# First stage of a two-block transformer kernel: the norm and the products of the first three weight tiles are made slice by slice, and six of sixteen modulation dots move to TensorE

### What does this kernel compute?

```python
c_act = jax.nn.silu(c)
for l in range(DEPTH):                       # DEPTH = 2
    mod = (c_act @ w_ada[l] + b_ada[l])[:, None, :]
    sh0, sc0, g0, sh1, sc1, g1, sh2, sc2, g2 = jnp.split(mod, N_MOD, axis=-1)
    h = _rmsnorm(x, norm_g[l, 0]) * (1.0 + sc0) + sh0
    x = x + 0.5 * g0 * _swiglu(h, ffn_w_gate[l, 0], ffn_w_up[l, 0], ffn_w_down[l, 0])
    ...                                      # token mix, second feed-forward part
# then a second block: token mix, and a feed-forward part that gathers rows of u_tab and v_tab by index
```

### What was edited?

The separate first stage is taken out, and a block `first_products` runs in its place, inside `ffn` of the first layer. It orders the loads anew (the first two scale rows, then `x`, then rows in the order in which slices need them). Six of the eight shift rows come in another layout and are multiplied on TensorE (`found`, eight matmuls of one column each); ten dots stay on VectorE. The norm's sum chain keeps its form. Once the root is there, ScalarE rounds three weight tiles, GpSimd makes their rests, and then, slice by slice, VectorE scales `x`, ScalarE makes shift, gain and the rounded input, GpSimd makes its rest, and TensorE multiplies it with all three tiles (`trio`). Tile 3 is split in this block too, and tiles 4 and 5 are loaded. `ffn` then goes on with tile 3. 

```diff
@@ first_modulation is taken out; first_products is put in @@
-def first_modulation(nc, T):
...
+ON_PE = 6
+TRIO = 3
+
+
+def first_products(nc, T, wrow, own, hh, hl, u, prod, ps, psD):
+
+    third, fourth, sq, xr = own
+    SLOTS = xr.shape[1]
+    M = T.sems.take(nc, "first", "lc_c lc_col lc_silu lc_const lc_x*2 lc_par lc_rest m_row*16 m_dot m_ch m_pre m_pd m_sg m_bg "
+                            "n_sq n_sum n_root n_rstd n_xr n_v n_hi n_lo w_in*6 w_hi w_lo")
+    raws = [T.wraw[:, 0], T.wraw[:, 1], third[:, :], fourth[:, :]]
+    shift, gain, above = T.mod[:, 0:8], T.gain[:, 0:8], T.mod[:, 8:16]
+    scale_at = lambda k: KD + k
+    bank = lambda b: (psD[:, 0], psD[:, 1], ps[:, TRIO])[b % 3]
+    dot_order = [scale_at(0), scale_at(1), 6, 7] + [scale_at(k) for k in range(2, KD)]
+    with nc.Block() as block:
+        @block.sync
+        def _(sp):
+            def row(b):
+                src = T.d["adap"][b] if b < ON_PE else T.d["ada"][0, b // 2][:, b % 2]
+                sp.dma_start(wrow[:, b], src).then_inc(M["m_row"][b], 16)
+
+            def weights(n):
+                sp.dma_start(raws[n], T.d["wts"][n]).then_inc(M["w_in"][n], 16)
+
+            def x(a):
+                sp.dma_start(T.xT[:, 4 * a:4 * a + 4], T.d["xT"][:, 4 * a:4 * a + 4]).then_inc(M["lc_x"][a], 16)
+
+            sp.dma_start(T.ccol[:, :], T.d["ccol"]).then_inc(M["lc_col"], 16)
+            sp.dma_start(T.crow[:, :], T.d["c"]).then_inc(M["lc_c"], 16)
+            row(scale_at(0))
+            row(scale_at(1))
+            x(0)
+            row(6)
+            sp.dma_start(T.const[:, :], T.d["const"]).then_inc(M["lc_const"], 16)
+            sp.dma_start(T.par[:, 0:P_LNG], T.d["par"][0][:, 0:P_LNG]).then_inc(M["lc_par"], 16)
+            x(1)
+            row(0)
+            weights(0)
+            row(7)
+            weights(1)
+            row(1)
+            weights(2)
+            for k in range(2, KD):
+                row(scale_at(k))
+                if k < ON_PE:
+                    row(k)
+                if k == 4:
+                    weights(3)
+            for n in (4, 5):
+                sp.wait_ge(M["w_lo"], n - 3)
+                sp.dma_start(T.wraw[:, n - 4], T.d["wts"][n]).then_inc(M["w_in"][n], 16)
+            sp.dma_start(T.par[:, P_LNG:], T.d["par"][0][:, P_LNG:]).then_inc(M["lc_rest"], 16)
+            sp.dma_start(T.q1[:, :], T.d["q1"]).then_inc(M["lc_rest"], 16)
+            for n in (4, 5):
+                sp.wait_ge(M["w_in"][n], 16)
+            sp.wait_ge(M["lc_rest"], 32)
+
+        @block.scalar
+        def _(act):
+            act.wait_ge(M["lc_col"], 16)
+            nc.scalar.activation(T.ccol[:, :], T.ccol[:, :], ACT.Silu).then_inc(M["lc_silu"], 1)
+            act.wait_ge(M["lc_c"], 16)
+            nc.scalar.activation(T.crow[:, :], T.crow[:, :], ACT.Silu).then_inc(M["lc_silu"], 1)
+            act.wait_ge(M["m_ch"], 3)
+            nc.scalar.activation(T.eps[:, 12:13], T.eps[:, 0:1], ACT.Sqrt).then_inc(M["m_pre"], 1)
+            for k in range(KD):
+                act.wait_ge(M["lc_x"][k // 4], 16)
+                if k >= 2:
+                    act.wait_ge(M["n_sum"], k - 1)
+                nc.scalar.activation(sq[:, k % 2], T.xT[:, k], ACT.Square).then_inc(M["n_sq"], 1)
+            act.wait_ge(M["n_sum"], KD)
+            nc.scalar.activation(T.root[:, :], T.psN[:, 0:TT], ACT.Sqrt, bias=T.eps[:, 0:1]).then_inc(M["n_root"], 1)
+
+            def round_weights(n):
+                act.wait_ge(M["w_in"][n], 16)
+                nc.scalar.activation(T.whi[:, n], raws[n], ACT.Copy).then_inc(M["w_hi"], 1)
+
+            for n in range(TRIO):
+                round_weights(n)
+            act.wait_ge(M["lc_par"], 16)
+            act.wait_ge(M["m_bg"], 1)
+            for k in range(KD):
+                if k == 5:
+                    round_weights(3)
+                if k < ON_PE:
+                    act.wait_ge(M["m_pd"], k + 1)
+                    found = bank(k)[:, k:k + 1]
+                else:
+                    act.wait_ge(M["m_dot"], dot_order.index(k) + 2)
+                    found = T.raw[:, k:k + 1]
+                nc.scalar.activation(shift[:, k:k + 1], found, ACT.Identity,
+                                     bias=T.par[:, P_BADA + k:P_BADA + k + 1]).then_inc(M["m_sg"], 1)
+                at = scale_at(k)
+                act.wait_ge(M["m_dot"], dot_order.index(at) + 2)
+                nc.scalar.activation(gain[:, k:k + 1], T.raw[:, at:at + 1], ACT.Identity,
+                                     scale=T.par[:, P_NG + k:P_NG + k + 1], bias=above[:, k:k + 1]).then_inc(M["m_sg"], 1)
+                act.wait_ge(M["m_sg"], 2 * k + 2)
+                act.wait_ge(M["n_xr"], k + 1)
+                nc.scalar.activation(hh[:, k], xr[:, k % SLOTS], ACT.Identity, scale=gain[:, k:k + 1],
+                                     bias=shift[:, k:k + 1]).then_inc(M["n_hi"], 1)
+
+        @block.gpsimd
+        def _(pool):
+            def rest(n):
+                pool.wait_ge(M["w_hi"], n + 1)
+                nc.gpsimd.tensor_tensor(T.wlo[:, n], raws[n], T.whi[:, n].bitcast(F32), ALU.subtract).then_inc(M["w_lo"], 1)
+
+            for n in range(TRIO):
+                rest(n)
+            for k in range(KD):
+                pool.wait_ge(M["n_hi"], k + 1)
+                pool.wait_ge(M["n_v"], k + 1)
+                nc.gpsimd.tensor_tensor(hl[:, k], u[:, k % 2], hh[:, k].bitcast(F32), ALU.subtract).then_inc(M["n_lo"], 1)
+                if k == 5:
+                    rest(3)
+
+        @block.tensor
+        def _(pe):
+            def found(b):
+                pe.wait_ge(M["m_row"][b], 16)
+                if b >= 3:
+                    pe.wait_ge(M["m_sg"], 2 * (b - 3) + 1)
+                for c in range(KD):
+                    mm = nc.tensor.matmul(bank(b)[:, b:b + 1], wrow[:, b, c * P:(c + 1) * P], T.ccol[:, c:c + 1],
+                                          start=c == 0, stop=c == KD - 1, skip_group_check=True)
+                mm.then_inc(M["m_pd"], 1)
+
+            def trio(k):
+                w = slice(k * P, (k + 1) * P)
+                pe.wait_ge(M["n_hi"], k + 1)
+                for j in range(TRIO):
+                    nc.tensor.matmul(ps[:, j], T.whi[:, j, w], hh[:, k], start=k == 0, stop=False)
+                    nc.tensor.matmul(ps[:, j], T.wlo[:, j, w], hh[:, k], start=False, stop=False)
+                pe.wait_ge(M["n_lo"], k + 1)
+                for j in range(TRIO):
+                    nc.tensor.matmul(ps[:, j], T.whi[:, j, w], hl[:, k], start=False, stop=k == KD - 1)
+
+            pe.wait_ge(M["lc_const"], 16)
+            keep_busy(nc, T, pe, psD[:, 1], 4)
+            for k in range(KD):
+                pe.wait_ge(M["n_sq"], k + 1)
+                token_sums(nc, T, T.psN, sq[:, k % 2], k == 0, k == KD - 1).then_inc(M["n_sum"], 1)
+                keep_busy(nc, T, pe, psD[:, 1], 1, 256)
+            pe.wait_ge(M["lc_silu"], 1)
+            found(0)
+            spread(nc, T, pe, M["n_rstd"], T.psN).then_inc(M["n_rstd"], 1)
+            found(1)
+            pe.wait_ge(M["w_lo"], TRIO)
+            for k in range(KD):
+                if k + 2 < ON_PE:
+                    found(k + 2)
+                trio(k)
+
+        @block.vector
+        def _(dve):
+            link = Chain(dve, M["m_ch"])
+            link.add(nc.vector.memset(T.eps[:, 0:1], EPS))
+            link.add(nc.vector.memset(T.eps[:, 1:2], LN_EPS))
+            link(nc.vector.memset(T.zero[:, :], 0.0))
+            dve.wait_ge(M["lc_silu"], 2)
+            dve.sem_inc(M["m_dot"], 1)
+
+            def dot(d):
+                b = dot_order[d]
+                dve.wait_ge(M["m_row"][b], 16)
+                mod_dot(nc, T, dve, M, wrow[:, b], prod, T.raw[:, b:b + 1], d)
+
+            def scaled(k):
+                if k >= SLOTS:
+                    dve.wait_ge(M["n_hi"], k - SLOTS + 1)
+                    dve.wait_ge(M["n_v"], k - SLOTS + 1)
+                nc.vector.tensor_tensor(xr[:, k % SLOTS], T.xT[:, k], T.psN[:, :], ALU.mult).then_inc(M["n_xr"], 1)
+
+            def moved(k):
+                dve.wait_ge(M["m_sg"], 2 * k + 2)
+                dve.wait_ge(M["n_xr"], k + 1)
+                if k >= 2:
+                    dve.wait_ge(M["n_lo"], k - 1)
+                nc.vector.tensor_scalar(u[:, k % 2], xr[:, k % SLOTS], gain[:, k:k + 1], shift[:, k:k + 1], ALU.mult,
+                                        ALU.add).then_inc(M["n_v"], 1)
+
+            for d in range(3):
+                dot(d)
+            dve.wait_ge(M["lc_par"], 16)
+            nc.vector.scalar_tensor_tensor(above, T.par[:, P_BADA + 8:P_BADA + 16], 1.0, T.par[:, P_NG:P_NG + 8], ALU.add,
+                                           ALU.mult).then_inc(M["m_bg"], 1)
+            dve.wait_ge(M["n_root"], 1)
+            widen(nc, T, dve, M["n_rstd"])
+            dot(3)
+            dve.wait_ge(M["n_rstd"], 4)
+            for k in range(2):
+                scaled(k)
```

(91 more changed lines are left out.)

### What did one profiled run look like?

How to read it: one execution, slowest core, us unless ns; L and a number is a source line. 1 busy time by engine, 2 the same in 40 slices (tenths; PEclk the granted TensorE clock), 3 DMA queues, 4 the chain that set the end, 5 groups by cost and what they waited for, 6 DMA issues and landing times. The chain is left out here.

```text
span 3688.9 us, 42867 instructions
## 1 busy us (share of the span) xinstructions
PE 3412.1 (92%) x14072; PEld 2357.5 (64%) x14072; DVE 2136.9 (58%) x4134; ACT 1320.3 (36%) x2721; POOL 1702.1 (46%) x1088
## 2 busy tenths in 40 slices
PE   8999999999999999999999999999878777877877
PEld 6888876788888888866888876755433333333332
DVE  5645557443326546566333046788878768767664
ACT  3332326443324332245433233444333233223322
POOL 2545532444455546423544533455545544444552
PEclk9999999999999999999999999999989998998999
DMA  6536430133445445300233331399999999999999
GB/s 250 190 114 239 155 103 2 47 98 95 158 142 188 159 160 211 138 29 13 91 97 97 103 98 46 140 409 421 421 412 422 422 422 421 422 422 414 422 422 378
DMA packets 140782, 829.41 MB, mean 225 GB/s; under 512 B 15704, under 2 KB 16864, under 8 KB 64352
## 3 DMA queue, kind: packets, MB, share of 16 engines
q0 software_dynamic: 73728, 536.90, 35.0%
q1 hardware_dynamic: 66912, 290.73, 22.9%
HBM read 825.48 MB, written 2.10 MB: 224 GB/s over the span
## 5 line engine op out<-in xcount | busy, mean ns | idle before, releaser
L282 POOL TENSOR_TENSOR wlo<-wraw,whi 128x1024 fp32r<-128x1024 f32 x344 | 872.8, 2542 | 1099.7 <-ACT whi L278 1099.5
L278 ACT ACTIVATE whi<-wraw 128x1024 fp32r<-128x1024 f32 x344 | 363.6, 1058 | 657.6 <-DMA wraw<-in_wts 385.4
L289 PE MATMUL f_ps<-f_hh,whi 128*128 128x512 f32 x1344 | 522.8, 389 | 0.0
L290 PE MATMUL f_ps<-f_hl,whi 128*128 128x512 f32 x1344 | 522.8, 389 | 0.0
L291 PE MATMUL f_ps<-f_hh,wlo 128*128 128x512 f32 x1344 | 522.8, 389 | 0.0
L598 DVE TENSOR_TENSOR f_a<-f_sg,f_ps 128x512 f32<-128x512 f32 x88 | 60.5, 688 | 504.7 <-PE f_ps L291 489.8
L2228 POOL DMA_INDIRECT g_own<-in_uv,idx x185 | 221.6, 1198 | 202.6 <-PE g_psF L2350 115.5
L2397 ACT ACTIVATE g_dotb<-g_dotb 128x4 f32<-128x4 f32 (+2 forms) x164 | 33.5, 204 | 773.3 <-DVE g_dotb L2640 645.2
L2228 POOL DMA_INDIRECT g_low<-in_uv,idx x151 | 180.2, 1194 | 266.3 <-PE g_psF L2350 222.5
L2350 PE MATMUL g_psF<-g_low,g_diagb 128*128 128x512 f32 x400 | 217.3, 674 | 80.1 <-ACT g_diagb L2409 80.1
L291 PEld LDWEIGHTS f_ps<-f_hh,wlo 128*128 128x128 f32 x1344 | 252.3, 188 | 52.7
(11 more groups left out here) (554 smaller groups left out, 6970.8 us busy)
## 6 DMA issues: line engine op xcount, KB each, us to landing
wraw<-in_wts SPq DMA_DIRECT2D x354, 512.0 KB, 3.5
m_wrow<-in_ada SPq DMA_DIRECT2D x44, 1024.0 KB, 7.5
m_erow<-in_ada SPq DMA_DIRECT2D x28, 1024.0 KB, 5.3
p_wt<-in_wtok SPq DMA_DIRECT2D x2, 3168.0 KB, 10.0
p_wt<-in_w SPq DMA_DIRECT2D x2, 3072.0 KB, 9.6
g_own<-in_uv,idx POOLq DMA_INDIRECT x185, 26.3
g_low<-in_uv,idx POOLq DMA_INDIRECT x151, 23.3
xT<-in_xT SPq DMA_DIRECT2D x2, 1024.0 KB, 17.9
```

Of the source, the lines that this page charges most:

```text
L278: self.nc.scalar.activation(self.T.whi[:, j % 4], self.T.wraw[:, j % 2], ACT.Copy).then_inc(self.M["w_hi"], 1)
L282: self.nc.gpsimd.tensor_tensor(self.T.wlo[:, j % 4], self.T.wraw[:, j % 2], self.T.whi[:, j % 4].bitcast(F32), ALU.subtract).then_inc(self ...
L289: self.nc.tensor.matmul(out, hi, xh, start=first, stop=False)
L290: self.nc.tensor.matmul(out, hi, xl, start=False, stop=False)
```

### How fast was the old version?

| what | value |
|---|---|
| time, median of 3 runs | 3691.99 us (3690.84 to 3694.74) |
| time of the profiled execution | 3690.65 us |
| its span | 3688.9 us |
| busy, whole span: PE / DVE / ACT / POOL | 92% / 58% / 36% / 46% |
| chain that ended last: DMA / PE / DVE / issue | 18% / 8% / 6% / 3% |

### What happened to the run time?

New time over old: 1.0032, so close to no change.

The changed kernel takes 3706.15 us (median, 3697.89 to 3714.97) against 3691.99 us before: ratio 1.0032, 95% interval 1.0022 to 1.0042, that is 8 to 16 us, a third of a percent, slower. Its profiled execution took 3706.54 us, with a span of 3704.8 us.

A forecast was written before the change was run, and what follows sets the result against it. TensorE was taken as the bound: first product at 42 us, plus 16.1 us products and 8.6 us dots, 67 us against 63; half clock adds some 16. The middle, 8 to 10 us late, gave 3701 us, range 3691 to 3716.

The forecast's parts named there:

- the mark: End of three weight tiles on TensorE before the change: pair ends at 57.6 us, 24 more matmuls, about 63 us.
- The sum: Path to the first product: root near 33 us, then rounding and three rests, 1.1 + 3 x 2.54 = 8.7, about 42 us.
- 72 products and four dots: TensorE's work after the first product: products 16.1 us, dots 8.6 us, ending at 67 us at full clock, 4 us late.
- all four slices with dots run at half clock: TensorE's slow case: the four dot slices cost 4 x 8.1 instead of 4 x 4.2, some 16 us more.
- the middle: Choice between full and half clock on TensorE: products 8 to 10 us later, kept to the end.
- two cases: TensorE's dot slices all at full clock, 4 us late, or all at half, some 16 us more.

### Why was the prediction right, and where its reasons were not?

The forecast was slower, 3701 us within 3691 to 3716; the kernel takes 3706.15 us, 0.32% (0.22 to 0.42%) more than before. The way and the size were right; of the reasons, one step was not.

The main cause: the change puts six modulation dots on TensorE, in its queue behind the norm's root, where they stand ahead of and between the products. Each is 16 weight loads of 128 columns for one-column matmuls. Before, VectorE made the same six dots first of all, at about 1.4 us each, and had them by 14.8 us. So the first product came 1.1 us later than before (47.19 against 46.10 us) although the root came 2.5 us earlier, and from there to the fourth weight tile (tile 3) it took 25.2 us against 16.8. Of these 8.5 us the three later dots hold 5.5 and the first slice, at half clock, some 1.8; the rest are mostly short waits. In a pair of kernels with the weight work and more of VectorE's dots cleared from behind the root, the six dots on TensorE gave 3705.93 us and on VectorE 3696.48 us, against 3693.37 us of the kernel before on the same chip: there the dots' place, with what it does to the clock, holds about 9.5 of the 12.6 us that are lost. The other 3.1 us stay: no kernel run here came out ahead of the kernel before.

But the dots are not the only chain. With the dots cut to an eighth and nothing else changed the kernel took 3703.03 us, a ratio (1.0029) that cannot be told from the changed kernel's, and tile 3 started only 1.7 us earlier: three tiles' rests and VectorE's turn of 2.98 us a slice stood right behind, and an estimated 2.4 us more were lost as the clock fell to 0.50 in a wait of 2.84 us near the end. With the weights rounded earlier and nothing else changed it took 3705.97 us; with both it took 3697.97 us, and tile 3 started 6.5 us earlier. What is common to the three chains is that work which the kernel before mostly did while its inputs landed now waits behind the sum chain's end, at 34.6 us: before, the three rests and 12 of the 16 dots were done ahead of the root, and after the change no rest and 3 dots.

Point by point:

- *TensorE multiplies without a gap from about 46 us on before, so the mark is the end of three tiles at 63 us.* Right: tile 3 started at 62.85 us before and at 72.43 us after, and the 9.6 us were kept, 10.8 us at the end of the first long loop.
- *The constants land at 12 us, and the root comes near 33 us.* Short by 2.3 and 1.6 us: 14.29 and 34.56 us. `x` did land earlier (its squares began at 11.32 us, against 22.17), but the sums waited for the constants and the filler, until 20.88 us. In the first 13 us the transfers moved 294 GB/s, against 348 before, so fewer bytes ahead did not mean an earlier landing. The first 16 us had 397 packets under 512 bytes, against 112; whether these slowed them was not tried.
- *The first product waits for the third weight tile's rest, until about 42 us.* This is the step that failed. That rest was ready at 43.54 us, but TensorE was still at its second dot until about 43.7 us and then made a third. With the rounding moved ahead of the root the rests were ready 6.1 us earlier, and the first product moved by 0.2 us, to 46.99 us. The sum left out what TensorE does in its own order between the root and that wait, two dots and the spreading at half clock. That the two chains ended within 0.2 us of each other, and so near the forecast 42 us, was chance.
- *After that 72 products and four dots take 24.7 us at full clock.* From the first product to the end took 70.99 + 0.84 - 47.19 = 24.6 us, but the agreement is luck: it was made up of three dots, not four, and a first slice at half clock.
- *If all four slices with dots run at half clock, some 16 us more; the middle is 8 to 10 us late.* The sizing was near: a slice with a dot took 3.9 us at full clock and 7.3 at half, where the sum had 4.2 and 8.1. The middle was a choice between two cases, and nothing in the sum said which would come. In the profiled execution the clock came back as the second of those slices began. In an execution of the kernel with earlier rounding it stayed at 0.50 from 28 to 73 us, and tile 3 began at 82.15 us; in the two other profiled kernels with all six dots on TensorE it began at 71.4 and 71.5 us. How the time divides between dots and clock stays open: filler matmuls of 512 instead of 256 columns between the sums held the clock at 1.00 through the sums and the first dot, but it was 0.50 again from 37 us, so no run had them all at full clock.
- *VectorE's and GpSimd's slice work is shorter than TensorE's.* Put without a number, and true only while the dots are there: 3.9 us a slice against VectorE's 2.98. A slice without a dot takes TensorE 2.04 us, and then VectorE sets the pace.

The Trainium skill, in "TensorE: Matmul & The Clock Gate", section "LDWEIGHTS (loading the stationary operand)", prices a weight load by its columns, whatever the contraction; for 128 columns its formula gives an estimated 128/1.2 = 107 ns. The trace comes near that at full clock, with 1.84 us / 16 = 115 ns for a load and its one-column matmul, and not at half, where it was 3.53 / 16 = 221 ns.

### What carries over to other kernels?

Before moving work to an engine that looks idle, list what that engine must do, in its own order, between the event that releases the stage and the first instruction that matters, and price it at the clock that rows show for that stretch. When a change puts work on several engines behind one late event, price each chain: taking the longest away may return little, as 1.7 us here, until the next is cleared too. Dots, roundings and rests that need only their own landed input belong in the time in which the engine waits for the late event; moving the weight work and three of VectorE's dots there gave nothing by itself here, and taking the six dots off TensorE as well gave 9.5 us. Count what the engine has queued ahead of the event, too: with ten dots there, VectorE's last ended 1.8 us behind the root.

### What did the runs show that was not expected?

VectorE stretches when it begins beside a working GpSimd. Its dot over 1024 columns takes 1.22 us alone and 1.98 to 2.21 us in slices in which GpSimd subtracts; a dot begun at 35.48 us, ahead of a rest that began at 35.85, kept its 1.22 us. The two copies that widen the norm took 0.49 us in the changed kernel, ahead of that rest, and 2.42 us with the six dots on VectorE, where GpSimd was then making a rest of 2.76 us. The Trainium skill, in "GPSIMD Engine Reference", section "8. Key points", says that GpSimd shares its SBUF interfaces with VectorE, with contention for instructions with two SBUF inputs or in a 2-port mode. The trace agrees for the dot, which has two such inputs; for the copies no run shows the mode.

Records of a busy TensorE say little of its clock: it was recorded busy for 5.00 of each 5 us from 28 to 73 us in one execution, and was granted 0.50 all through.
